# Ten pairs of the first FFN product's channel blocks by seven half-size products, two pairs interleaved on TensorE

## The edit

The first 12 of the 32 channel blocks of a stage are done as before. The other 20 are taken as 10 pairs: a pair (256 channels, 1024 inputs, 1024 tokens) is a 2x2 by 2x2 block product, done by seven products of four matmuls each. Their operands are four sums of the tokens (`form_T`, once a stage) and four sums of weights per pair (`form_S`), by VectorE. Three products are copied out of PSUM by ScalarE and added back by VectorE, while others are summed on top of them in the bank. TensorE takes the products of two neighbouring pairs in turns (`W_SEQ`). Relu and square of these blocks are done by ScalarE, for one quarter by VectorE. The last four operand sets of the second product and the LN1 affines move to other places.

```diff
+N_CONV = 12
+N_PAIR = (32 - N_CONV) // 2
+BEAT = (("P1", 0), ("P2", 0), ("P4", 1), ("P6", 0), ("P3", 1), ("P5", 0), ("P7", 0))
+
+def beats(kinds):
+
+    return [(b, kind, b - late) for b in range(N_PAIR + 1) for kind, late in kinds if 0 <= b - late < N_PAIR]
+
+W_SEQ = [(kind, n) for _, kind, n in beats(BEAT)]
+ADDED = [(kind, n) for _, kind, n in beats((("C22", 1), ("C11", 0), ("C12", 1)))]
+SQUARED = [(kind, n) for _, kind, n in beats((("C22", 1), ("C11", 0), ("C21", 1)))]
+N_W, N_3 = 7 * N_PAIR, 3 * N_PAIR
+N_HID = 2 * N_CONV + N_PAIR
...
 def f1_steps():
     for half in range(2):
-        for fc in range(16):
+        for fc in range(N_CONV):
             yield fc, half
-    for fc in range(16, 32):
-        for half in range(2):
-            yield fc, half
-
-F2_BANK = {"M4": 0, "M3": 4, "M2": 0, "M6": 4, "M1": 0, "M5": 4, "M7": 0}
+
+F2_BANK = {"M4": 4, "M3": 0, "M2": 4, "M6": 0, "M1": 4, "M5": 0, "M7": 4}
...
-PRE_A = {5: 0, 7: 1, 9: 2, 11: 3}
-PRE_Y = {1: 4, 2: 5, 3: 6, 4: 7, 5: 8, 6: 9}
-PRE_F = {7: 10, 14: 11, 21: 12, 29: 13, 37: 14, 45: 15}
-N_EARLY = 10
+PRE_A = {5: 0, 7: 1, 8: 2, 10: 3, 11: 4}
+PRE_Y = {oc: 5 + oc for oc in range(7)}
+PRE_F = {4: 12, 19: 13}
+PRE_BEAT = {3: 14, 7: 15}
+N_EARLY = 12
+PRE_SETS = (6, 10)
...
-AFF_AT = {12 + 3 * tt: tt for tt in range(8)}
+    return (k % 2, k // 2) if k < N_EARLY else (1, N_EARLY // 2 + k - N_EARLY)
+
+AFF_AT = {8: 0, 9: 1, 10: 2, 11: 3}
+AFF_BEAT = {1: 4, 2: 5, 4: 6, 5: 7}
+T_AT = {14: (0, 1), 17: (2, 3)}
...
+        Ts = xs
+        Ss = [t4[3 + i][:, 0:1024].bitcast(BF16).rearrange("p (s k n) -> p s k n", s=4, k=4) for i in range(2)]
+        copy1, copy3 = t4[0][:, 0:512], t4[0][:, 512:1024]
+        copy2 = [t4[1][:, 0:512], t4[1][:, 512:1024]]
+        u11, u22, u12, u21 = t2
...
+                    for kind, n in W_SEQ:
+                        ib = W_PLAN["F1"][N_CONV // 2 + n]
+                        W, S = block(st, ib), Ss[n % 2]
+                        x, y, z = n % 2, 2 + n % 2, 4 + n % 2
+                        lo, hi = slice(0, 512), slice(512, 1024)
+                        if kind == "P1":
+                            slot_ready(st, ib)
+                            e.wait_ge(*((a_u, squared_no(st, "C21", n - 2) + 1) if n >= 2 else (a_relu, f1_no(st, N_CONV - 8 + x, 1) + 1)))
+                            parts = [(W[:, k, 0:128], x1T[:, k, lo]) for k in range(4)]
+                        elif kind == "P2":
+                            e.wait_ge(*((d_u, added_no(st, "C11", n - 2) + 1) if n >= 2 else (a_relu, f1_no(st, N_CONV - 8 + z, 1) + 1)))
+                            parts = [(W[:, 4 + k, 0:128], x1T[:, 4 + k, lo]) for k in range(4)]
+                        elif kind == "P6":
+                            e.wait_ge(a_copy, copy_no(st, 0, n) + 1)
+                            e.wait_ge(d_S, (st * N_PAIR + n) * 4 + 4)
+                            e.wait_ge(d_T, st * 4 + 4)
+                            parts = [(S[:, 1, k, :], Ts[1][:, k, :]) for k in range(4)]
+                        elif kind == "P7":
+                            e.wait_ge(a_copy, copy_no(st, 1, n) + 1)
+                            parts = [(S[:, 2, k, :], Ts[2][:, k, :]) for k in range(4)]
+                        elif kind == "P4":
+                            e.wait_ge(a_copy, copy_no(st, 2, n) + 1)
+                            parts = [(W[:, 4 + k, 128:256], Ts[3][:, k, :]) for k in range(4)]
+                        elif kind == "P5":
+                            e.wait_ge(*((d_u, added_no(st, "C12", n - 2) + 1) if n >= 2 else (a_relu, f1_no(st, N_CONV - 8 + y, 1) + 1)))
+                            parts = [(S[:, 0, k, :], Ts[0][:, k, :]) for k in range(4)]
+                        else:
+                            e.wait_ge(d_u, added_no(st, "C22", n) + 1)
+                            parts = [(S[:, 3, k, :], x1T[:, 4 + k, hi]) for k in range(4)]
+                        onto = kind in ("P6", "P7", "P4", "P3")
+                        bank = {"P2": z, "P5": y, "P3": y}.get(kind, x)
+                        for k, (l, r) in enumerate(parts):
+                            i = e.matmul(ps[:, bank, :], lhsT=l, rhs=r, start=k == 0 and not onto, stop=k == 3, skip_group_check=onto)
+                        i.then_inc(pe_w, 1)
...
+                    def copy(i, n, out, bank, product, reader):
+                        e.wait_ge(pe_w, w_no(st, product, n) + 1)
+                        if reader is not None and reader[1] >= 0:
+                            e.wait_ge(d_u, added_no(st, *reader) + 1)
+                        e.activation(out=out, in_=ps[:, bank, :], func=AF.Copy).then_inc(a_copy, 1)
+
+                    def relu(kind, n, u, source):
+                        e.activation(out=u[:], in_=source, func=AF.Relu).then_inc(a_u, 1)
+
+                    def square(kind, n, u, row, cols):
+                        e.wait_ge(a_u, squared_no(st, kind, n) + 1)
+                        e.activation(out=hid[:, N_CONV + 2 * n + row, cols:cols + 512], in_=u[:], func=AF.Square).then_inc(a_hid, 1)
+
+                    for b in range(N_PAIR + 1):
+                        if b:
+                            copy(2, b - 1, copy3, (b - 1) % 2, "P7", ("C22", b - 2))
+                        if b < N_PAIR:
+                            copy(0, b, copy1, b % 2, "P1", ("C11", b - 1))
+                        if b:
+                            e.wait_ge(d_u, added_no(st, "C22", b - 1) + 1)
+                            relu("C22", b - 1, u22, u22[:])
+                            square("C22", b - 1, u22, 1, 512)
+                        if b < N_PAIR:
+                            e.wait_ge(d_u, added_no(st, "C11", b) + 1)
+                            relu("C11", b, u11, u11[:])
+                            copy(1, b, copy2[b % 2], b % 2, "P6", ("C12", b - 2))
+                            square("C11", b, u11, 0, 0)
+                        if b:
+                            e.wait_ge(pe_w, w_no(st, "P4", b - 1) + 1)
+                            if b == 1:
+                                e.wait_ge(d_hid, st * N_HID + 2 * N_CONV)
+                            else:
+                                e.wait_ge(a_hid, squared_no(st, "C21", b - 2) + 1)
+                            relu("C21", b - 1, u21, ps[:, (b - 1) % 2, :])
+                            square("C21", b - 1, u21, 1, 0)
...
+                    def affine(tt):
+                        e.wait_ge(d_xbf, st * 8 + tt + 1)
+                        e.scalar_tensor_tensor(out=rq[tt], in0=rq[tt], scalar=st1[tt][:, 4:5], in1=b1[:, 0:1024], op0=ALU.mult, op1=ALU.add).then_inc(d_aff, 1)
+
+                    def form_T(i):
+                        b11, b12, b21, b22 = x1T[:, 0:4, 0:512], x1T[:, 0:4, 512:1024], x1T[:, 4:8, 0:512], x1T[:, 4:8, 512:1024]
+                        a, b = ((b12, b11), (b22, Ts[0]), (b22, b12), (b21, Ts[1]))[i]
+                        if i == 0:
+                            for tt in range(8):
+                                e.wait_ge(l_x1T[tt], 16 * st + 16)
+                            e.wait_ge(pe_o, st * 8 + 8)
+                        else:
+                            e.wait_ge(d_T, st * 4 + i)
+                        e.tensor_tensor(out=Ts[i], in0=a, in1=b, op=ALU.subtract).then_inc(d_T, 1)
+
+                    def form_S(n):
+                        ib = W_PLAN["F1"][N_CONV // 2 + n]
+                        i = st * NBLK + ib
+                        e.wait_ge(l_slot[i % NS], landed(i))
+                        W, S = block(st, ib), Ss[n % 2]
+                        if n >= 2:
+                            e.wait_ge(pe_w, w_no(st, "P3", n - 2) + 1)
+                        a11, a12, a21, a22 = W[:, 0:4, 0:128], W[:, 4:8, 0:128], W[:, 0:4, 128:256], W[:, 4:8, 128:256]
+                        done = (st * N_PAIR + n) * 4
+                        e.tensor_tensor(out=S[:, 0], in0=a21, in1=a22, op=ALU.add).then_inc(d_S, 1)
+                        e.tensor_tensor(out=S[:, 2], in0=a11, in1=a21, op=ALU.subtract).then_inc(d_S, 1)
+                        e.wait_ge(d_S, done + 1)
+                        e.tensor_tensor(out=S[:, 1], in0=S[:, 0], in1=a11, op=ALU.subtract).then_inc(d_S, 1)
+                        e.wait_ge(d_S, done + 3)
+                        e.tensor_tensor(out=S[:, 3], in0=a12, in1=S[:, 1], op=ALU.subtract).then_inc(d_S, 1)
+
+                    def add(kind, n, product, i, u, bank, copied):
+                        e.wait_ge(pe_w, w_no(st, product, n) + 1)
+                        e.wait_ge(a_copy, copy_no(st, i, n) + 1)
+                        if kind != "C12" and n:
+                            e.wait_ge(a_hid, squared_no(st, kind, n - 1) + 1)
+                        e.tensor_tensor(out=u[:], in0=ps[:, bank, :], in1=copied, op=ALU.add).then_inc(d_u, 1)
+
                     for fc, half in f1_steps():
-                        n = f1_no(st, fc, half)
-                        e.wait_ge(a_relu, n + 1)
-                        if (fc, half) == (31, 0):
```

(105 more changed lines are left out.)

14 lines of the change are left out of this document (5 added, 9 removed).

## What the kernel has to compute

```python
x = _layernorm(ALPHA * x + mix, ln1_g[l], ln1_b[l])
hid = jnp.square(jax.nn.relu(jnp.einsum('bsd,df->bsf', x, w_ff1[l])))   # 1024 -> 4096 channels
ffn = jnp.einsum('bsf,fd->bsd', hid, w_ff2[l])
x = _layernorm(ALPHA * x + ffn, ln2_g[l], ln2_b[l])
```

## The kernel as it stood

| | us |
|---|---|
| time of three runs | 1113.73, 1218.89, 1303.49 |
| profiled execution, its own time | 1113.9 |
| its span on the slowest core (cores 1111.2 to 1112.4) | 1112.4 |
| TensorE busy | 1097.0 (99%) |
| VectorE busy | 601.3 (54%) |
| ScalarE busy | 297.1 (27%) |
| GpSimd busy | 154.6 (14%) |
| TensorE's share of the chain that ended last | 98% |
| mean granted TensorE clock (cores) | 0.996 to 0.997 |

### Profiler output for the unedited kernel

One profiled execution on the slowest core, in us unless ns is written; L12 is line 12 of the kernel. 1 busy time (PEld: TensorE's weight loads), 2 busy tenths in 40 slices (PEclk: granted clock), 3 DMA queues, 4 the chain that ended last, 5 costly groups with the idle time before them and its releaser, 6 DMA issues.

```text
span 1112.4 us, 15989 instructions; the slowest of 8 cores (1111.2 to 1112.4 us)
## 1 busy us (share of the span) xinstructions
PE 1097.0 (99%) x5552; PEld 532.4 (48%) x5552; DVE 601.3 (54%) x899; ACT 297.1 (27%) x511; POOL 154.6 (14%) x256
## 2 busy tenths in 40 slices
PE   8999999999999999999999999999999999999995
PEld 3455555444444444444455555554444444444443
DVE  2855565334348763774556545642223676437666
ACT  2233422111124332302332343221111343330032
POOL 4511210001113110011010120000000221001000
PEclk9999999999999999999999999999999999999998
DMA  9996699999994898998998539575443726527582
GB/s 153 153 172 117 94 161 209 159 157 164 131 137 83 102 149 134 236 218 140 222 163 162 104 98 189 74 105 82 58 74 54 123 48 97 112 77 131 139 198 82
DMA packets 71742, 146.33 MB, mean 132 GB/s; under 512 B 21872, under 2 KB 41840, under 8 KB 71152
## 3 DMA queue, kind: packets, MB, share of 16 engines
q0 software_dynamic: 31632, 88.09, 55.3%
q1 hardware_dynamic: 40032, 57.22, 19.5%
HBM read 210.30 MB, written 18.87 MB: 206 GB/s over the span
## 4 chain that ended last, share of the span: by engine, by line
PE 98%; DMA 1%; DVE 0%; issue 0%; DVEq 0%; ACT 0%; ACTq 0%; POOLq 0%
PE ps L375 66%; PE ps L683 17%; PE ps L639 5%; PE ps L549 5%; PE ps L389 3%; PE ps L481 1%; DMA regR<-xT 1%; PE ps L575 1%; PE ps L556 0%; DVE regQ L1181 0%; DVE regQ L975 0%; PE ps L394 0%; DVEq L370 0%; DVE regQ L1117 0%; DVE st L1133 0%
## 5 line engine op out<-in xcount | busy, mean ns | idle before, releaser
L375 PE MATMUL ps<-regR,ring 128*128 128x512 bf16 (+1 forms) x3072 | 609.5, 357 | 0.1
L375 PEld LDWEIGHTS ps<-regR,ring 128*128 128x128 bf16 x3072 | 298.1, 98 | 292.6 <-issue 1.1
L375 PE MATMUL ps<-regP,ring 128*128 128x512 bf16 x640 | 144.0, 379 | 0.0
L683 PE MATMUL ps<-ring,regP 128*128 128x512 bf16 (+1 forms) x656 | 139.2, 374 | 0.0
L1051 DVE TENSOR_TENSOR t<-ps,t 128x512 f32<-128x512 f32 x64 | 44.1, 691 | 167.6 <-ACT t L842 167.6
L1222 POOL DMA_DIRECT2D ring<-wblk x112 | 60.4, 546 | 449.4 <-PE ps L375 398.0
L1095 DVE TENSOR_TENSOR regP<-t 128x512 bf16<-128x512 f32 x128 | 85.4, 689 | 68.5 <-ACT t L862 68.3
L862 ACT ACTIVATE t<-ps 128x512 f32<-128x512 f32 x128 | 76.2, 597 | 138.3 <-PE ps L375 113.2
L683 PEld LDWEIGHTS ps<-ring,regP 128*128 128x128 bf16 x656 | 64.2, 98 | 74.2
L375 PEld LDWEIGHTS ps<-regP,ring 128*128 128x128 bf16 x640 | 62.5, 98 | 75.9 <-issue 0.9
L842 ACT ACTIVATE t<-ps,colv 128x512 f32<-128x512 f32 x64 | 43.9, 689 | 189.8 <-PE ps L375 189.8
(11 more groups left out here) (104 smaller groups left out, 784.4 us busy)
## 6 DMA issues: line engine op xcount, KB each, us to landing
ring<-wblk POOLq DMA_DIRECT2D x96, 512.0 KB, 10.7
ring<-scratch SPq DMA_DIRECT2D x40, 512.0 KB, 6.0
bigW<-wbig POOLq DMA_DIRECT2D x4, 2048.0 KB, 22.8
regQ<-x SPq DMA_DIRECT2D x16, 512.0 KB, 25.7
ring<-w2q POOLq DMA_DIRECT2D x16, 512.0 KB, 7.5
y<-regQ SPq DMA_DIRECT2D x15, 512.0 KB, 7.7
ring<-wblk POOLq DMA_DIRECT2D x16, 384.0 KB, 9.8
regR<-xT POOLq DMA_DIRECT2D x16, 256.0 KB, 15.8
```

The source lines that it names most:

```text
L375: i = e.matmul(ps[:, bank, o:o + n], lhsT=l, rhs=r, start=k == 0, stop=k == len(pairs) - 1)
L683: return e.matmul(ps[:, bank, 0:n], lhsT=left(q, k, slice(t * 128, (t + 1) * 128)), rhs=W[:, k, c:c + n], start=q == 0 and k == 0 and not ...
```

## Measured

New time over old: 1.0057, so slower.

The changed kernel takes 1120.09 us (median of five runs, 1119.7 to 1121.02) against 1114.31 us before: ratio 1.0057, 95% interval 1.0039 to 1.0075. It is slower by 0.6%; forecast were 8 us less. (Two of the five runs of before, 1218.89 and 1303.49 us, were in a slower state of the chip and are not in the ratio.)

What follows compares the result with a forecast made beforehand. TensorE was taken to bound the first FFN product: 17 us saved, less 4 for engine exchange, 4 for operand sets and 1 for start and end, gives 8 us of 1113.7. Predicted 1105.5 us, range 1098 to 1117.

Steps and rivals of the forecast that it cites:

- 17 - 4 - 4 = 9 us: First FFN product, both stages: matmul saving less engine exchange less two operand sets in the beats, leaving 9 us gained.
- 1 us for its start and end: First FFN product: a further 1 us taken off the gain for start and end of the beats.
- The saving by fewer matmuls: First FFN product: 472 matmuls instead of 512 a stage save 8.7 us each, 17.3 us in all, if TensorE never waits.
- About 2 us a stage given back by the exchange between ScalarE and VectorE: First FFN product: the engines taking turns make a beat 6.2 us, not 6.06, losing some 2 us a stage.
- 2 us for each operand set in the beats: First stage's first FFN product: two beats also carry an operand set on VectorE, 2 us lost for each.
- The strongest way to lose: First FFN product: beats of 7.5 us or more, and late loads holding VectorE: 1137 us; slower by over 2%, chance 0.05.
- the first theory: First stage's mixer, follow-up forecast: putting set 3's load back in GpSimd's queue brings the time to about 1104 to 1106 us.

## Looking back

### Why the prediction was wrong

**The main cause.** The change also moved operand sets of the second FFN product (sums of weights: GpSimd loads the raw weights, VectorE forms the sums, SyncE stores them in HBM) into the first stage's mixers and projections: twelve instead of ten, through the same two buffers. The load of set 3 came to stand ahead of block loads in GpSimd's queue and waited 29.5 us there for the store that empties its buffer; TensorE then waited 11.4 to 14.1 us for a block, and its next 24 matmuls took 7.07 us instead of 4.21. Moving only that load in the kernel before cost 18.3 us (1132.76 against 1114.45). Putting ten sets back to their places turned the changed kernel from 0.6% slower to 0.5% faster (1108.78 us), though that run leaves out two sets' loads and sums. Against 10.6 us gained in the product stood 14 to 18 us lost in the mixers.

**The step that failed** is the sum: 17 us for the matmuls that go, less 4 for the exchange between ScalarE and VectorE, less 4 for two operand sets in the product, "17 - 4 - 4 = 9 us", less 1 us for its start and end. It counted the cost of operand sets only inside the first FFN product, where the text was looking, and put at nothing the sets that the diff moved elsewhere; that term measured 14 to 18 us. The description of the change says that the last four sets move, but `PRE_A` and `PRE_Y` in the diff also bring set 2 from block 9 to block 8, set 3 from 11 to 10, set 4 from the projections to block 11, and sets 10 and 11 from the product into the projections. Both needed facts were in the trace of before: the store of set 1 left at 129.54 us and took 31.1 us to land, and the load that reuses its buffer went at 161.21, within 1 us of that landing, while block loads went out ahead of it, at 144 to 160 us. A wait put in front of those was worth up to 17 us of delay for them.

**The saving by fewer matmuls: right.** 40 matmuls of 0.2164 us, 8.7 us a stage, was the bound; the second stage got 6.9. The product alone gained 10.6 us, more than the 8 us forecast for the kernel.

**About 2 us a stage given back by the exchange between ScalarE and VectorE: right in size, wrong in place, so the size was luck.** By the old rate (110.3 us for 512 matmuls) 472 take 101.7 us; the second stage's product took 103.5, so 1.8 us were lost. But the beats (rounds of 28 matmuls) did not stretch from 6.06 to 6.2 us: 248 matmuls ran at 0.2168 us each. What is lost lies at the start and end of the beats, 0.9 us of it in one wait for ScalarE's copy ahead of the last two products.

**2 us for each operand set in the beats: somewhat high.** The first stage's product took 3.1 us more than the second's, and leaving the sums out took 3 us away: 1.5 us for each set.

**The strongest way to lose** was named as beats of 7.5 us in place of 6.06. The beats held; the kernel ended slower by another road, late loads, which the text named only beside it, and for VectorE in the product, not for TensorE in the mixers.

**Putting the one load back was not enough**, which was a miss of the first theory too: with nothing else changed the kernel took 1116.86 us, still slower than before (1.0024). The standstill was gone, but the chain of load, sums and store over two buffers now had no slack: VectorE waited 76 us for raw weights on the slowest core of that run, and 10.2 us of waits reached TensorE; on the quickest core it waited 19 us and the mixers and projections took 321.2 us. In the changed kernel as it was, VectorE's waits of this kind after 180 us were 2 to 39 us a core, 6.1 us on the slowest. That the standstill itself had given the chain its slack fits these numbers, but no run shows it. That twelve sets are too many for the two buffers rests on the run with ten at their old places, which changes number and places together.

The Trainium skill, "DMA: Bandwidth & Descriptors", section "Issuing engines are not separate DMA queues", says that transfers started by ScalarE, SyncE or GpSimd run on the same 16 DMA engines and interleave. The trace agrees: the store of set 1, issued by SyncE, took 29.33 us to land while GpSimd's 2 MB load and SyncE's own loads of x ran beside it at a DMA share of 0.82 to 1.01.

The Trainium skill, "TensorE: Matmul & The Clock Gate", section "What's actually happening", says that the idle array is gated to half its clock and that activity releases it. The trace agrees: granted clock 0.53 in a slice within the 14.05 us of idleness and 0.62 in the slice that follows, 1.00 before the idleness and again from 188.8 us.

### What to carry to other kernels

Read every line of a diff that moves work in time, also work that is only "made room for": a shorter product was sold against side work that went to a tighter place. In the changed kernel one load that waited 29.5 us held five block loads behind it in GpSimd's queue, so before moving such a load, look at what stands behind it and at how long the transfer that it waits for takes in that stretch (29.3 us here), not at its median (12.9 us over the sixteen larger stores of that core). Two buffers in turn carry no more than one load, forming and store per buffer and period; where they have no slack, taking one wait away can bring up the next, as here.

### What was not expected of the hardware

The stores of operand sets (256 and 384 KB) took 3.3 to 36.8 us to land in one trace, the slowest where the DMA engines were busy throughout (share 0.96 to 1.02 from 140 to 180 us). Interleaving two pairs hid nearly all of the exchange between TensorE, ScalarE (82% busy) and VectorE (72%, 38.67 of 53.70 us): TensorE was busy for all of 53.70 us in the second stage.
